# Value products of attention per head instead of per pair of heads, and the query product of a gated recurrence on GpSimd

### What is the reference?

```python
def attend(q, k, v):
    s = jnp.einsum('bqhd,bkhd->bhqk', q, k, preferred_element_type=jnp.float32) * ATTN_SCALE
    p = jax.nn.softmax(s, axis=-1).astype(v.dtype)
    return jnp.einsum('bhqk,bkhd->bqhd', p, v)

def _hgrn_scan(q, k, v, lf, S):
...
        b = jnp.cumsum(fc, axis=2)
        rel = jnp.where(causal, b[:, :, :, None, :] - b[:, :, None, :, :], -jnp.inf)
        a = jnp.einsum('bhtk,bhtsk,bhsk->bhts', qc, jnp.exp(rel), kc)
        o = jnp.einsum('bhts,bhsv->bhtv', a, vc) + jnp.einsum('bhtk,bhkv->bhtv', qc * jnp.exp(b), S)
...
```

### What was edited?

The list of attention units runs head by head, with no pairing. Each unit makes its own value product: the weights are the values of both heads of its pair (128 columns), the result has 128 partitions, and VectorE takes the 64 that belong to the head, with a cast and a subtraction per unit. The buffers of transposed probabilities go from four to two. In the HGRN scan the product of the query factor with the query goes from VectorE to GpSimd, in a loop of its own between two norms; TensorE waits for it by the same semaphore.

```diff
@@ -330,15 +330,14 @@
 
         def attention_units(t0):
 
-            return [(2 * pair + s, tc, CTX if tc * P < CTX else T)
-                    for pair in range(HEADS // 2) for tc in range(t0 // P, T // P) for s in range(2)]
+            return [(hd, tc, CTX if tc * P < CTX else T) for hd in range(HEADS) for tc in range(t0 // P, T // P)]
 
 
         latent = arena[:, 0:4, :]
         conv_in = arena[:, 4:12, :]
         q_heads, k_heads = arena[:, 12:21, :], arena[:, 21:29, :]
         values = arena[:, 29:33, :]
-        probs, probs_turned = arena[:, 33:36, :], arena[:, 36:40, :]
+        probs, probs_turned = arena[:, 33:36, :], arena[:, 36:38, :]
         latent_rms, latent_rinv = arena[:, 38:40, :], arena[:, 40:42, :]
         rope_tmp = arena[:, 42, :]
         SCORE_BANKS = (2, 4, 5)
@@ -826,20 +825,19 @@
                                                        probs[:, m % 3, c * P:(c + 1) * P], ident)
                         last.then_inc(sem(f"prob_turned{tag}"), 1)
                     m = n - 3
-                    if 0 <= m < len(units) and m % 2:
-                        r, keys = m // 2, units[m][2]
+                    if 0 <= m < len(units):
+                        hd, tc, keys = units[m]
                         pe.wait_ge(sem(f"prob_turned_moved{tag}"), m + 1)
-                        pe.wait_ge(sem(f"roped{tag}"), 5) if r == 0 else None
-                        if r >= 2:
-                            pe.wait_ge(sem(f"attended{tag}"), r - 1)
+                        pe.wait_ge(sem(f"roped{tag}"), 5) if m == 0 else None
+                        if m >= 2:
+                            pe.wait_ge(sem(f"attended{tag}"), m - 1)
                         for c in range(keys // P):
-                            for s in range(2):
-                                hd = units[m - 1 + s][0]
-                                last = nc.tensor.matmul(bank[r % 2][VD * s:VD * s + VD, 0:P], values[:, c, hd * VD:(hd + 1) * VD],
-                                                        probs_turned[:, (m - 1 + s) % 4, c * P:(c + 1) * P], start=c == 0,
-                                                        stop=c == keys // P - 1, skip_group_check=True)
+                            v0 = hd // 2 * P
+                            last = nc.tensor.matmul(bank[m % 2][:, 0:P], values[:, c, v0:v0 + P],
+                                                    probs_turned[:, m % 2, c * P:(c + 1) * P], start=c == 0,
+                                                    stop=c == keys // P - 1)
                         last.then_inc(sem(f"attend_sum{tag}"), 1)
-                pe.wait_ge(sem(f"attended{tag}"), len(units) // 2)
+                pe.wait_ge(sem(f"attended{tag}"), len(units))
                 pe.wait_ge(sem(f"conv_out{tag}"), 4)
                 out_product(f"out{i}", tag, t0, f"norm3{i}")
 
@@ -1277,9 +1275,9 @@
                     if m >= 0:
                         keys = units[m][2]
                         act.wait_ge(sem(f"prob_turned{tag}"), m + 1)
-                        if m >= 4:
-                            act.wait_ge(sem(f"attend_sum{tag}"), (m - 4) // 2 + 1)
-                        nc.scalar.activation(probs_turned[:, m % 4, 0:keys], bank[6 + m % 2][:, 0:keys], ACT.Copy)\
+                        if m >= 2:
+                            act.wait_ge(sem(f"attend_sum{tag}"), m - 1)
+                        nc.scalar.activation(probs_turned[:, m % 2, 0:keys], bank[6 + m % 2][:, 0:keys], ACT.Copy)\
                             .then_inc(sem(f"prob_turned_moved{tag}"), 1)
                 out_product(f"out{i}", f"norm3{i}", AT[f"up2{i}", 0])
 
@@ -1845,13 +1843,13 @@
                         nc.vector.tensor_scalar(probs[:, m % 3, 0:keys], probs[:, m % 3, 0:keys], small[:, 16 + m % 4:17 + m % 4],
                                                 None, ALU.mult).then_inc(sem(f"prob{tag}"), 1)
                     m = n - 3
-                    if 0 <= m < len(units) and m % 2:
+                    if 0 <= m < len(units):
                         hd, tc, _ = units[m]
-                        dve.wait_ge(sem(f"attend_sum{tag}"), m // 2 + 1)
-                        out_ = bank[m // 2 % 2][:, 0:P]
-                        high = h_hi[:, hd // 2, tc * P:(tc + 1) * P]
-                        own.link(nc.vector.tensor_copy(high, out_))
-                        nc.vector.tensor_tensor(h_lo[:, hd // 2, tc * P:(tc + 1) * P], out_, high.bitcast(F32),
+                        half = slice(VD * (hd % 2), VD * (hd % 2) + VD)
+                        dve.wait_ge(sem(f"attend_sum{tag}"), m + 1)
+                        high = h_hi[half, hd // 2, tc * P:(tc + 1) * P]
+                        own.link(nc.vector.tensor_copy(high, bank[m % 2][half, 0:P]))
+                        nc.vector.tensor_tensor(h_lo[half, hd // 2, tc * P:(tc + 1) * P], bank[m % 2][half, 0:P], high.bitcast(F32),
                                                 ALU.subtract).then_inc(sem(f"attended{tag}"), 1)
                     if n in CONV_STEPS[i]:
 
@@ -1986,7 +1984,6 @@
                         nc.vector.tensor_tensor(k, k_hg[0][:, :, CTX:], k_hg[1][:, :, CTX:], ALU.add).then_inc(sem("hg_scaled"), 1)
                         return
                     dve.wait_ge(sem("hg_exp"), n + 1)
-                    nc.vector.tensor_tensor(q, q, q_hg, ALU.mult).then_inc(sem("hg_query_scaled"), 1)
                     if stage in ("ctx0", "ctx1"):
                         last = nc.vector.tensor_tensor(k, k, k_hg[n][:, :, 0:CTX], ALU.mult)
                     else:
@@ -2226,6 +2223,11 @@
             if until is None:
                 pool.wait_ge(sem("ctx2_loaded"), 16)
                 add_squares("norm_a")
+
+                for n in range(len(HG_STAGES) - 1):
+                    pool.wait_ge(sem("hg_exp"), n + 1)
+                    q = hg_factor[n % N_FACTORS][0]
+                    nc.gpsimd.tensor_tensor(q, q, q_hg, ALU.mult).then_inc(sem("hg_query_scaled"), 1)
                 add_squares("norm_b")
                 add_squares("final2")
```

### Where does the old version spend its time?

One profiled execution on the slowest core, in us unless ns is written; L12 is line 12 of the kernel. 1 busy time (PEld: TensorE's weight loads), 2 busy tenths in 40 slices (PEclk: granted clock), 3 DMA queues, 4 the chain that ended last, 5 costly groups with the idle time before them and its releaser, 6 DMA issues.

```text
span 2415.7 us, 32046 instructions
## 1 busy us (share of the span) xinstructions
PE 2292.0 (95%) x12948; PEld 1860.3 (77%) x12948; DVE 1199.2 (50%) x2060; ACT 870.5 (36%) x1411; POOL 133.5 (6%) x104
## 2 busy tenths in 40 slices
PE   6999999998999999999999999989997996889998
PEld 4777777864777787777777788579996885658888
DVE  4333323547563332354333337775544857457984
ACT  4322222425442222243222225454444454332233
POOL 1000000023100000000000000310011000000001
PEclk9999999999999999999999999999997998889999
DMA  7444455220134444444444423234552221013433
GB/s 276 192 157 192 157 200 201 88 87 18 70 130 184 175 174 182 171 171 170 179 180 168 157 105 123 99 116 182 176 191 87 95 99 51 1 62 133 155 141 139
DMA packets 48457, 340.16 MB, mean 141 GB/s; under 512 B 5184, under 2 KB 7232, under 8 KB 7616
## 3 DMA queue, kind: packets, MB, share of 16 engines
q1 hardware_dynamic: 47136, 336.46, 37.1%
q10 hardware_dynamic: 1184, 1.74, 0.2%
HBM read 337.13 MB, written 1.05 MB: 140 GB/s over the span
## 4 chain that ended last, share of the span: by engine, by line
PE 87%; DVE 7%; ACT 3%; issue 1%; DMA 1%; POOL 0%; SPq 0%; ACTq 0%; DVEq 0%; POOLq 0%
PE bank L509 43%; PE bank L517 21%; PE bank L998 6%; PE bank L481 4%; PE bank L583 3%; PE bank L594 1%; PE bank L838 1%; PE bank L796 1%; ACT w_hi L1049 1%; DVE w_lo L1499 1%; PE bank L816 1%; DMA raw<-stream 1%; DVE h L1979 1%; PE bank L793 1%; DVE small L1836 1%
## 5 line engine op out<-in xcount | busy, mean ns | idle before, releaser
L1499 DVE TENSOR_TENSOR w_lo<-raw,w_hi 128x1024 fp32r<-128x1024 f32 (+1 forms) x389 | 469.1, 1206 | 912.4 <-ACT w_hi L1049 911.8
L1049 ACT ACTIVATE w_hi<-raw 128x1024 fp32r<-128x1024 f32 (+1 forms) x389 | 403.4, 1037 | 1074.1 <-PE bank L509 1011.6
L509 PE MATMUL bank<-hidden_hi,w_hi 128*128 128x512 f32 (+1 forms) x1392 | 496.0, 366 | 2.5 <-ACT w_hi L1049 2.5
L509 PE MATMUL bank<-hidden_lo,w_hi 128*128 128x512 f32 (+1 forms) x1392 | 492.5, 363 | 0.0
L509 PE MATMUL bank<-h_hi,w_hi 128*128 128x512 f32 (+1 forms) x1416 | 463.1, 344 | 6.2 <-ACT w_hi L1049 4.7
L509 PE MATMUL bank<-h_lo,w_hi 128*128 128x512 f32 (+1 forms) x1416 | 459.4, 341 | 0.0
L517 PE MATMUL bank<-hidden_hi,w_lo 128*128 128x512 f32 (+1 forms) x1392 | 308.5, 363 | 2.0 <-DVE w_lo L1499 2.0
L509 PEld LDWEIGHTS bank<-hidden_hi,w_hi 128*128 128x128 f32 x1392 | 263.4, 189 | 55.2 <-issue 15.6
L509 PEld LDWEIGHTS bank<-h_hi,w_hi 128*128 128x128 f32 x1416 | 269.5, 190 | 43.0 <-issue 7.8
L509 PEld LDWEIGHTS bank<-hidden_lo,w_hi 128*128 128x128 f32 x1392 | 263.5, 189 | 39.7
L509 PEld LDWEIGHTS bank<-h_lo,w_hi 128*128 128x128 f32 x1416 | 269.6, 190 | 29.9 <-issue 0.5
(11 more groups left out here) (264 smaller groups left out, 2101.6 us busy)
## 6 DMA issues: line engine op xcount, KB each, us to landing
raw<-stream SPq DMA_DIRECT2D x317, 1024.0 KB, 4.9
x<-x_in SPq DMA_DIRECT2D x1, 2048.0 KB, 10.1
x<-ctx_in ACTq DMA_DIRECT2D x1, 1024.0 KB, 7.0
out<-x SPq DMA_DIRECT2D x2, 512.0 KB, 3.0
consts<-consts_in ACTq DMA_DIRECT2D x1, 672.0 KB, 8.0
consts<-consts_in SPq DMA_DIRECT2D x1, 464.5 KB, 3.9
params<-params_in SPq DMA_DIRECT2D x1, 413.5 KB, 3.3
```

The source lines that it names most:

```text
L509: last = nc.tensor.matmul(acc, w_hi[:, buffer, kc, :], v(first_chunk + kc), start=start and kc == n == 0, stop=False)
L1049: nc.scalar.activation(w_hi[:, buffer, 0:chunks, :], raw[at % RING][:, 0:chunks, sub * P:(sub + 1) * P], ACT.Copy)\
L1499: nc.vector.tensor_tensor(w_lo[:, buffer, 0:chunks, :], raw[at % RING][:, 0:chunks, sub * P:(sub + 1) * P], w_hi[:, buffer, 0:chunks, :].b ...
```

### How long did it take before?

| what | value |
|---|---|
| time, median of 3 | 2423.39 us (2417.59 to 2423.54) |
| the profiled execution: its time, its span | 2417.59 us, 2415.7 us |
| TensorE (PE) busy | 2292.0 us, 95% |
| VectorE (DVE) busy | 1199.2 us, 50% |
| ScalarE (ACT) busy | 870.5 us, 36% |
| GpSimd (POOL) busy | 133.5 us, 6% |
| chain of waits by engine | PE 87%, DVE 7%, ACT 3% |
| stretch 1548 to 1592 us (second layer's attention inside): PE, DVE, ACT busy | 37.81, 31.83, 24.56 us of 44.00 |
| stretch 2005 to 2070 us (HGRN scan inside): PE, DVE, ACT, POOL busy | 38.05, 56.05, 27.64, 0.00 us of 65.00 |

### What happened to the run time?

The kernel now needs 0.57% more time.

The changed kernel takes 2436.34 us (median of 5, 2434.52 to 2438.7) against 2423.54 us of the kernel before (2417.59 to 2424.49) on the same chip: ratio 1.0057, 95% interval 1.0042 to 1.0074, 13 us slower. The change was forecast to save 8 us.

A forecast was written before the change was run, and what follows sets the result against it. No engine was full in attention, where TensorE would pace long pairs and VectorE short ones; VectorE was the recurrence's chain. 2423.4 + 1 (attention) - 9 (recurrence) = 2415 us, range 2403 to 2428.

The forecast's parts named there:

- 12.3 us of VectorE freed: Gated recurrence: moving ten query products of 1.235 us from VectorE's chain to GpSimd frees 12.3 us.
- 9 us net gain: Gated recurrence: net -9 us after the freed VectorE time, TensorE's last-level wait and VectorE's slowing.
- the term for VectorE slowed by GpSimd: Gated recurrence: some slowing of VectorE by GpSimd running beside it, costing 1 to 2 us.
- GpSimd's product was sized: Gated recurrence: about 2.8 us for 1024 columns, from 1.38 us for 512, inside a stage of about 5 us.
- TensorE's wait for GpSimd's late product: Gated recurrence: TensorE's product starts no later, except after the last level, where it waits about 1 us more.
- the rhythm: Attention: becomes even, TensorE 2.3 us per unit against half of 4.42, VectorE about 2.1 hidden under it.
- 16 long pairs: Attention, pairs with 512 keys per unit: each loses 0.2 us, +3 us in all.
- the prediction's 0.9: Attention: value products estimated at 0.9 us per unit, so TensorE gains about 0.9 us of work per pair.
- the short pairs: Attention, eight short pairs: VectorE sets the pace and loses its waits while doing more, -2 us.
- the +1 us that was forecast for all attention: Attention in total: +3 us for long pairs and -2 us for short ones, taken as +1 us.
- The second cast and subtraction: Attention: VectorE gains a second cast and subtraction, twice 0.29 us per pair.

The follow-up runs named there:

- The attention part alone: Changed kernel with the recurrence's query product back on VectorE; value products and casts per head, units head by head: 2427.28 us against 2422.33 us of the kernel before.
- the two parts alone: Against the kernel before (2422.33 us): only the per-head attention, head by head, 2427.28 us; only the query product moved to GpSimd, 2432.16 us.

### Why was the prediction wrong?

The prediction was 2415 us, 8 us less than before; the changed kernel took 2436.34 us against 2423.54, 13 us more.

**The main cause: GpSimd's product does not run beside VectorE's two-source instructions, they exclude each other.** The prediction counted 12.3 us of VectorE freed in the HGRN scan by moving ten query products to GpSimd, allowed 1 to 2 us for slowing of VectorE, and expected 9 us net gain. With that move alone, attention as before, the kernel took 2432.16 us against 2422.33 us: 10 us lost. This step failed, by 19 us: the term for VectorE slowed by GpSimd was taken as 1 to 2 us and ate more than the whole gain. In the changed kernel GpSimd's product ran from 2055.47 to 2057.83 us, and VectorE's next difference, 0.70 us by itself in the scan before, took 2.57 us and ended 0.55 us after it. Per stage that adds 1.9 us to VectorE's chain, where the product had cost it 1.13 us before: a stage went from 5.96 to 6.74 us. VectorE's busy time in the scan rose from 56.76 to 65.40 us although it had ten instructions less.

That it is the two engines' instructions that exclude each other, and not a late result or the common factor buffer, is shown by ten idle GpSimd products put beside the kernel before, on a buffer that nothing else used and nobody waited for: 2437.47 us against 2422.33 us. There a GpSimd product that takes 2.35 us alone took 11.84 us: it was held while VectorE issued two-source differences and products one after the other, and got in when VectorE came to its masked copies from PSUM; they ran beside GpSimd in 0.72 us each, as they do alone. The Trainium skill, "SBUF — State Buffer", section "Who interferes with whom", states it so: a VectorE instruction with two SBUF inputs contends with a GpSimd instruction that reads SBUF, and whoever has the shared ports keeps them for the whole instruction while the other fully blocks. The trace agrees: 2.57 us for a difference of 0.70 us, and 0.72 us for the masked copy, which has one SBUF input. In one thing it goes further: the product that took 11.84 us waited for a series of VectorE instructions, not for one. An estimate by that rule, a GpSimd product less what runs beside the masked copy, is 2.36 - 0.34 = about 2 us per stage against 1.13 us saved.

The trace of the kernel before already held the sign, in another part of the kernel. There GpSimd adds squares while VectorE runs a fused operation on 128x256 elements, in one place with both tensors in SBUF (L1549) and in another with one of them in PSUM (L1710):

```profile
376.66 1.29 POOL L2195 TENSOR_TENSOR rinv<-rinv,squares 128x512 f32<-128x512 f32 x1 [25.23 <-ACT squares L1066]
377.02 1.22 DVE L1549 SCALAR_TENSOR_TENSOR hidden_lo<-x,scales,hidden_hi 128x256 fp32r<-128x256 f32 x1 [4.37 <-ACT hidden_hi L1075]
...
648.77 1.81 POOL L2195 TENSOR_TENSOR rinv<-rinv,squares 128x512 f32<-128x512 f32 x1 [3.63 <-ACT squares L1066]
...
649.35 0.87 DVE L1710 SCALAR_TENSOR_TENSOR x<-bank,gates,x 128x256 f32<-128x256 f32 x2
```

With both in SBUF it takes 0.48 us alone and 1.22 us here, ending 0.3 us after GpSimd; all 23 that began during a GpSimd sum took 0.57 to 1.28 us. With one in PSUM it kept its 0.48 us in all 17 cases beside GpSimd. So, by these rows, it is where the operands lie that decides, and not the kind of operation.

**GpSimd's product was sized near enough.** The prediction took it as 2.8 us, twice the 1.38 us of a 512-column sum; it took 2.35 us where it got in at once. What was missing was not its length but whom it stops.

**TensorE's wait for GpSimd's late product was expected for the last level only, at 1 us.** It came elsewhere, at the start of the scan: with the move alone, one product took 8.50 us, held by VectorE's own series of instructions, TensorE waited 5.23 us for it and VectorE 6.21 us for TensorE. In the changed kernel GpSimd got its turn earlier and nothing waited for its products. At the last level there GpSimd's product ended at 2078.05 us, and TensorE started at 2079.25, after VectorE's key product, which GpSimd had held up (3.17 us for two pieces, 1.33 before).

**Attention, the split of the value product: the rhythm came as forecast, the loss in the second layer did not.** The prediction said that a value product per unit would make the rhythm even, with 0.9 us for scores, 0.5 for transposes and 0.9 for values, 2.3 us per unit, and that 16 long pairs (two units of 512 keys) would lose 0.2 us each; eight of them, 1.6 us, lie in the second layer. The chain of waits of the changed kernel there (start us, us, line):

```profile
1573.15 0.86 PE bank L815 x2
1574.01 0.44 PE bank L824 x4
1574.45 0.89 PE bank L836 x8
1575.34 0.86 PE bank L815 x2
```

The unit takes 2.19 us, all of it TensorE, against 2.21, half of 4.42, before: the three parts were rounded up by 0.1 us together, and that was nearly the whole forecast loss. Eight 128-wide matmul instructions take 0.89 us; before, sixteen 64-wide ones for two units took 1.09 us, so TensorE gained 0.7 us of work per pair (the prediction's 0.9 does not follow from its own figures either: twice 0.9 less 1.09 is 0.7). The second layer lost 0.1 to 0.2 us in the orders that ran at full clock (36.4 or 36.5 us against 36.3). The 1.6 us of the changed kernel's second layer is TensorE's clock: granted 0.96 in that stretch instead of 1.00, as it was at the lower of its two levels (0.51) from 1559.1 to 1562.6 us, after 4.1 us in which TensorE had been busy for 2.3, and one value product in its chain takes exactly twice the usual:

```profile
1559.95 1.78 PE bank L836 x8
```

The attention part alone, head by head, shows the same 38.5 us and 0.96; two other orders with the same second layer show 1.00. Why the clock fell in this order alone is not shown.

**Attention, the first layer: the short pairs did not gain 2 us, and the order of units was not priced.** The prediction expected the eight short pairs (units of 256 keys) to gain 2 us, as VectorE loses its waits, and the eight long pairs here to lose 1.6 us. With the units in the order of before, VectorE did lose waits, 4.9 us instead of 11.3 ahead of its reductions and casts, but its busy time rose from 49.05 to 57.23 us, and the layer lost 2.3 us. The prediction also left out that head by head the first layer alternates two 256-key and two 512-key units. With everything per unit but the pairs' order kept, the kernel took 2423.3 us; head by head 2427.28 us, and alternating unit by unit 2431.29 us, against 2422.33, 2422.33 and 2424.47 us of the kernel before. So the split itself costs about 1 us in time (interval -2 to +3 us), near the +1 us that was forecast for all attention, but by luck: the two layers lost 0.1 to 0.2 and 2.3 us where +1.6 and -0.4 were added up. The order costs another 4 us, of which the second layer's clock can be 1.4. Runs of four equal units are as good as runs of sixteen, runs of two cost 3.5 us more in the first layer's stretch, runs of one 6.2. A chain in the changed kernel's first layer, where the two engines take turns:

```profile
587.34 0.86 PE bank L815 x2
588.21 0.22 PE bank L824 x2
588.42 0.89 PE bank L836 x8
589.32 0.88 PE bank L815 x2
...
590.22 0.70 DVE small L1834
...
591.20 0.49 DVE arena L1843
...
591.72 0.30 DVE h_hi L1851
...
592.38 0.69 DVE h_lo L1858
```

TensorE's step holds the scores of one unit, the transposes of the second before it and the values of the third, so with runs of two it mixes short and long work in one step, and VectorE stands waiting for a long step (589.32 to 590.20) before it has a series of its own to do. That this mixture within three units is the reason is argued from the chain, and a bad meeting of the order with the rotating score banks and buffers is not ruled out; what the runs show is that the order costs, that shorter runs of equal units cost more, and that the price per change is not fixed.

**The second cast and subtraction: as priced.** The prediction took them at 0.29 us each. The cast of 64 partitions takes 0.289 us, that of 128 took 0.292: halving the partitions saves nothing, so twice the casts are twice the price.

Together the two parts alone add 5 + 10 us, the whole 13 us, within their intervals.

### What carries over to other kernels?

Before work goes from VectorE to GpSimd, look at what VectorE does in the meantime: if its instructions there take two operands from SBUF, the move stops them for the length of the GpSimd instruction, and an idle GpSimd is no free engine. A product that takes 1.2 us on VectorE and 2.35 us on GpSimd is then a loss even though the profile shows GpSimd 6% busy. The sign can be read before the move: look in the trace for the same VectorE operation beside GpSimd and away from it. In a pipeline whose step handles three units at once, changing the order of the units is a change of its own: here runs of four equal units were as good as runs of sixteen and runs of two were not, so time the order apart from the rest.

### What did the runs show of the hardware that was not expected?

The exclusion can starve: an idle GpSimd product of 2.35 us took 11.84 us, held by a series of VectorE instructions of 0.6 to 1.2 us each and not by just one of them. GpSimd's spans in a profile are rough; VectorE's stretched instructions and the kernels' times carry the finding.

In a record, the wait for the other engine is counted as busy time of the instruction (differences at 1176 ns on average instead of 699, a GpSimd product at 8.50 us), so no idle time and no releaser shows it; the sign is one and the same instruction with two very different durations.

One source in SBUF is not always enough to be safe: in the changed kernel's first layer VectorE's scaling of 128x256 elements from SBUF to SBUF, 0.35 us alone, took 0.58 and 1.16 us the two times it ran beside GpSimd.
